# Moving the mask row for keys that do not exist from a TensorE product to a VectorE addition on the bias table

### What is the reference?

```
def swa_mixer(h, w_qkv, q_gain, k_gain, sinks, w_o, rel_bias):
    ...
    scores = jnp.einsum('bnqhgd,bnkhd->bnhgqk', q, kb).astype(jnp.float32) * (HEAD_DIM ** -0.5)
    dist, bucket = _rel_buckets()
    bias = rel_bias.astype(jnp.float32)[bucket]
    ...
    scores = scores + bias
    valid = ((dist >= 0) & (dist < WINDOW))[None] & ((blk > 0) | (kk >= BLOCK))
    scores = jnp.where(valid[None, :, None, None], scores, -jnp.inf)
    ...
    m = jnp.maximum(jnp.max(scores, axis=-1, keepdims=True), sink)
    p = jnp.exp(scores - m)
    denom = jnp.sum(p, axis=-1, keepdims=True) + jnp.exp(sink - m)
```

### What does the change do?

The one-row product, and the two small tiles it reads, are gone. Instead VectorE adds the row to the first 128 columns (`BACK`) of the bias table in place, for four heads at a time, in four instructions of 69 x 512, one in each of the steps m = 3 to 6 of the first down projection. `shift_scores` waits for these instead of for the table's load. ScalarE's two copies that made `beyond` and `ones_r` are gone too.

```diff
-            act.wait_ge(rows_landed, 16)
-            act.activation(beyond[:].rearrange("p (x n) -> p x n", x=2),
-                           rowp[0:1, PR_KEYS:PR_KEYS + WIN].unsqueeze(1).broadcast_to([1, 2, WIN]), ACT.Copy)\
-                .then_inc(beyond_ready, 1)
-            act.activation(ones_r[:], ones[0:1, 0:NQ], ACT.Copy).then_inc(beyond_ready, 1)
...
+            def mask_bias(n):
+
+                four = slice(4 * n, 4 * n + 4)
+                if n == 0:
+                    dve.wait_ge(bias_landed, 16)
+                    dve.wait_ge(rows_landed, 16)
+                table = bias[0:NQ, four, 0:BACK]
+                dve.tensor_tensor(table, table, rowp[0:NQ, PR_KEYS:PR_KEYS + BACK].unsqueeze(1)
+                                  .broadcast_to([NQ, 4, BACK]), ALU.add).then_inc(bias_masked, 1)
+
             for m in range(KT):
                 advance(ahead_of(C_DN0, PAIRS, m))
+                if 3 <= m < 7:
+                    mask_bias(m - 3)
                 dve.wait_ge(chunk_used, last_chunk(C_DN0, PAIRS, m))
                 add_halves(m, A_DN0)
...
-            dve.wait_ge(bias_landed, 16)
+            dve.wait_ge(bias_masked, HEADS // 4)
             shift_scores(0, 0)
...
-                pe.wait_ge(beyond_ready, 2)
                 keys = k_t[:, c].rearrange("p x n -> p (x n)")
                 for i in some:
                     scores_at = ps[0:NQ, S_BANKS[c][i], 0:2 * WIN]
-                    pe.matmul(scores_at, ones_r[0:1, :], beyond[0:1, :], start=True, stop=False)
-                    pe.matmul(scores_at, qt[:, c, i * NQ:(i + 1) * NQ], keys, start=False, stop=True).then_inc(s_full, 1)
+                    pe.matmul(scores_at, qt[:, c, i * NQ:(i + 1) * NQ], keys, start=True, stop=True).then_inc(s_full, 1)
```

More of the change, by code:

```diff
@@ L226, in build @@
         valid_sb = sb("valid_sb", [P, 1])
-        beyond = sb("beyond", [1, 2 * WIN], F32R)
-        ones_r = sb("ones_r", [1, NQ], F32R)
         squares = [sq[:, 0, :], sq[:, 1, :]] + [mix_w[:, i, 0:XW] for i in range(6)]
@@ L319, in build @@
         prod_lo = sem("prod_lo")
-        beyond_ready = sem("beyond_ready")
+        bias_masked = sem("bias_masked")
         kv_zeroed = sem("kv_zeroed")
```

### What did one profiled run look like?

How to read it: one execution, slowest core, us unless ns; L and a number is a source line. 1 busy time by engine, 2 the same in 40 slices (tenths; PEclk the granted TensorE clock), 3 DMA queues, 4 the chain that set the end, 5 groups by cost and what they waited for, 6 DMA issues and landing times. The chain is left out here.

```text
span 477.1 us, 7996 instructions; the slowest of 8 cores (476.0 to 477.1 us)
## 1 busy us (share of the span) xinstructions
PE 461.4 (97%) x2868; PEld 388.6 (81%) x2868; DVE 382.7 (80%) x636; ACT 311.6 (65%) x549; POOL 203.6 (43%) x207
## 2 busy tenths in 40 slices
PE   7899999999999999999999999999999999999995
PEld 7789999999999999999999899994754454555562
DVE  3776769778477899999999976687885788898992
ACT  4755668776345788878787655347652887777870
POOL 0645400555132124656555542145200177777880
PEclk9999999999999999999999999999999999999998
DMA  7899997543697888665666586765554899999980
GB/s 227 291 294 319 224 287 234 191 148 134 167 338 245 243 268 245 207 246 190 222 221 196 203 273 212 231 209 179 166 188 133 259 324 338 336 327 320 335 273 25
DMA packets 34747, 112.90 MB, mean 237 GB/s; under 512 B 3657, under 2 KB 8185, under 8 KB 34707
## 3 DMA queue, kind: packets, MB, share of 16 engines
q1 hardware_dynamic: 32352, 110.30, 71.1%
q10 hardware_dynamic: 2227, 2.03, 2.3%
q0 software_dynamic: 128, 0.05, 0.0%
HBM read 110.92 MB, written 1.45 MB: 236 GB/s over the span
## 5 line engine op out<-in xcount | busy, mean ns | idle before, releaser
L849 DVE TENSOR_TENSOR w_l<-raw_a,w_h 128x1024 fp32r<-128x1024 f32 x127 | 157.5, 1259 | 28.0 <-ACT w_h L592 27.4
L1246 PE MATMUL ps<-hn_s,w_h 128*128 128x392 f32 x480 | 142.5, 366 | 0.4
L592 ACT ACTIVATE w_h<-raw_a 128x1024 fp32r<-128x1024 f32 x127 | 130.5, 1048 | 6.6 <-PE ps L1247 2.6
L1247 PE MATMUL ps<-hn_s,w_l 128*128 128x196 f32 x480 | 121.1, 252 | 0.0
L1247 PEld LDWEIGHTS ps<-hn_s,w_l 128*128 128x128 f32 x480 | 91.7, 191 | 0.0
L1246 PEld LDWEIGHTS ps<-hn_s,w_h 128*128 128x128 f32 x480 | 90.1, 188 | 1.7 <-issue 1.4
L1246 PE MATMUL ps<-act_s,w_h 128*128 128x392 f32 x304 | 89.2, 365 | 1.0 <-DVE w_l L849 0.6
L1247 PE MATMUL ps<-act_s,w_l 128*128 128x196 f32 x304 | 76.7, 252 | 0.0
L849 DVE TENSOR_TENSOR w_l<-raw_b,w_h 128x1024 fp32r<-128x1024 f32 x54 | 66.2, 1248 | 11.2 <-ACT w_h L592 11.1
L522 POOL TENSOR_TENSOR ff_p<-ff_c 128x196 f32<-128x196 f32 x22 | 37.4, 1699 | 56.5 <-ACT ff_c L692 56.5
L1246 PEld LDWEIGHTS ps<-act_s,w_h 128*128 128x128 f32 x304 | 57.1, 188 | 2.1 <-DVE w_l L849 1.1
(11 more groups left out here) (184 smaller groups left out, 798.7 us busy)
## 6 DMA issues: line engine op xcount, KB each, us to landing
raw_a<-stream SPq DMA_DIRECT2D x136, 512.0 KB, 6.3
raw_b<-stream SPq DMA_DIRECT2D x64, 512.0 KB, 6.2
mix_w<-ws_t SPq DMA_DIRECT2D x4, 528.0 KB, 8.0
mix_b<-b_s SPq DMA_DIRECT2D x4, 392.0 KB, 8.9
rel_lines<-line_sb ACTq DMA_DIRECT2D x1, 1138.5 KB, 14.7
h<-x_t SPq DMA_DIRECT2D x2, 520.0 KB, 6.1
bias<-rel_lines ACTq DMA_DIRECT2D x1, 845.2 KB
out<-h SPq DMA_DIRECT2D x2, 138.0 KB
```

Of the source, the lines that this page charges most:

```text
L592: act.activation(halves(c)[0], raw(c), ACT.Copy).then_inc(hi_split, 1)
L849: dve.tensor_tensor(halves(c)[1], raw(c), halves(c)[0].bitcast(F32), ALU.subtract)\
L1246: pe.matmul(both, stat_h, mov, start=start, stop=False)
L1247: return pe.matmul(both[:, 0], stat_l, mov_h, start=False, stop=stop)
```

### What were the times without the change?

| what | before |
|---|---|
| time, median of 3 runs | 479.42 us (479.33 to 479.86) |
| time of the profiled execution | 479.11 us |
| its span on the slowest core | 477.1 us |
| PE busy, whole span | 461.4 us (97%) |
| DVE busy, whole span | 382.7 us (80%) |
| PE / DVE busy from 286 to 312 us (end of the first down projection) | 26.00 / 17.15 us of 26.00 |
| PE / DVE busy from 330 to 352 us (scores and softmax) | 21.92 / 18.76 us of 22.00 |
| PE / DVE busy from 352 to 370 us (output projection) | 17.31 / 11.85 us of 18.00 |
| PE busy and DMA share from 385 to 400 us (second MLP) | 14.94 us of 15.00, 1.00 |

### What was predicted before the run?

The prediction took TensorE to bound the kernel at the scores and in the first down projection; 2.6 us of removed products less 0.6 us of waits gave 2.0 us, so 477.4 us, range 476.2 to 478.9 us.

### What happened to the run time?

The kernel needs nearly the same time, 0.31% less.

| what | before | after |
|---|---|---|
| time, median of 6 runs each | 479.65 us (479.33 to 480.03) | 477.77 us (477.41 to 478.70) |
| ratio, 95% interval | | 0.9969 (0.9959 to 0.9979), 1.5 us (1.0 to 2.0) |
| time of the profiled execution, span of core 1 | 479.11, 477.1 us | 477.41, 474.4 us |
| PE busy, whole span | 461.4 us (97%) | 458.5 us (97%) |
| DVE busy, whole span | 382.7 us (80%) | 384.2 us (81%) |

The kernel is faster, by less than 0.5%: the two medians lie 1.88 us apart, and the ratio, with its interval, says 1.0 to 2.0 us.

A forecast was written before the change was run, and what follows sets the result against it.

The forecast's parts named there:

- What bounds the kernel: Where the score products go, 330 to 352 us: TensorE bounds, busy 21.92 of 22.00 us, and stays packed to the end.
- The price of a product: In the scores: each removed one-row product frees 0.32 us of TensorE's order, eight free 2.6 us.
- the closing up of the score products: In the scores: score products may close up a little, no longer alternating with another kind; no size given.
- The waits: Second group's scores wait some 0.3 us for values VectorE places; another 0.3 us of waits from later softmax to output projection.
- The sum: Whole kernel: 2.6 us less 0.6 of waits gives 2.0 us, so 477.4 us.
- The additions: First down projection: four VectorE additions of 69 x 512, about 0.65 us each, fit idle time and cost nothing at the end.
- The bad case of the forecast: Additions take twice the estimate, stall TensorE 0.8 us in each of four steps; score gain 2.0 us: 480.6 us; slower 0.04.
- The weight loads: Second MLP: loads are started by slots that come free, so they move with the rest although DMA is full.

### Why the prediction came out as it did

The main cause of the outcome: taking eight one-row products out of TensorE's order shortened it by about 3.5 us, and VectorE, which then had no idle time left in the second group of heads, made TensorE wait and so took 1.5 to 1.7 us of that back. With two of VectorE's splits moved behind the first attention outputs (one run), TensorE waited nowhere ahead of the output projection and started it 3.58 us earlier than in the kernel before (19.91 us after the first turning of the keys, which lies just ahead of the scores, against 23.49); in the changed kernel itself it starts 1.90 us earlier (21.59). What remained was 2.04 us in the traces (144.13 to 142.09 us from the first turning of the keys to the end of VectorE's last addition, as medians of the eight cores), and 1.5 us (1.0 to 2.0) in the times.

- **What bounds the kernel.** Forecast: TensorE, packed from the scores to the end. That held for the kernel before: with the products put in a second time it took 1.53 us longer, as much as they added to TensorE's order, eight times 0.18 to 0.19 us. In the kernel after it no longer holds between the second group's scores and the softmax behind them.
- **The price of a product.** Forecast: 0.32 us each, 2.6 us in all, with a little more if the score products closed up. This step failed in size. It read the price off the start of one instruction to the start of the next, and put the closing up of the score products at nearly nothing. Four score products took 4.41 us with the one-row products and 2.65 us without: 0.44 us each, 3.5 us in all, of which some 0.12 us each is the closing up. Issuing each one-row product twice added only 0.18 us a time, so more than half of the price lay in its standing alone between two score products. The period from one pair to the next, with and without, was the quantity to estimate.
- **The waits.** Forecast: 0.3 us for the values that VectorE places and 0.3 us more further on. This failed in size too. The trace shows 1.00 us and 0.29 us of idle time, and the path up to the output projection lost 1.68 us (21.59 against 19.91 us in the kernel where TensorE did not wait there), so that some 0.4 us of the loss does not show as idle time. TensorE came to the values 1.86 us earlier rather than the forecast 1.3, while VectorE's split ahead of them stands where it stood, 14.57 us after the turning of the keys on the profiled core, before (14.56) as after. The kind of wait and its place were right; that it grows with every further gain was not seen. With the values placed ahead of the splits, both waits went and 1.32 us came back at the next thing that TensorE needs of VectorE, with the end at 142.15 us: the wait is the sign, and VectorE's amount of work is the limit, as far as reordering can show it; no run took work off VectorE. With two splits moved further back, TensorE waited 1.86 us at the second softmax and the end came 0.7 us later than in the changed kernel.
- **The sum.** Forecast: 2.6 less 0.6, which is 2.0 us and 477.4 us. Measured: 477.77 us. The sum came out near by luck: two terms were too small by about the same amount, 0.9 us of gain and 0.9 us or a little more of waits.
- **The additions.** Forecast: 0.65 us each, in idle time, no cost. They took 0.68 us each and cost nothing: with them put into the kernel before, the stretch from one step ahead of them to the turning of the keys took 43.52 us, as without, and the rest 144.12 us against 144.13. But the idle time that was read, 1.23 us, stands in front of the second addition and not of the first, which pushed VectorE back by some 0.5 us; the wait of the next step took that up. The bad case of the forecast, a stall in each of the four steps, did not come.
- **The weight loads.** Forecast: they move with the rest. From the start of the output projection to the end the changed kernel takes 120.5 us and the kernel before 120.6; nothing was given back there.

### What carries over to other kernels?

A small product between two larger ones of another kind can cost more than its columns, here 0.44 us against the 0.18 us of a second one beside it: read its price from the period with and without it, not from its own row. When an engine that is full gets work taken away, look at how much idle time the engine beside it has in the same stretch, here 1.66 us; the gain, 1.9 to 2.0 us of 3.5, ended not far beyond it, and in the two orders tried, moving the other engine's pieces about only moved the wait. Work that needs no data of the moment, like a row added to a table, belongs where its engine is idle anyway.

### What did the runs show that was not expected?

TensorE's clock fell to half after short waits in some kernels and not in others. With the one-row products kept for the second group alone, TensorE waited 1.1 us and went on with such a product: the granted clock was 0.50 for about 3 us on cores 0, 4 and 5 and for 10 us on core 6, and the kernel took 480.01 to 483.24 us, more than the kernel before, though it does less work. The changed kernel waits 1.00 us at the same place with full products behind it, and the kernel before has the one-row products without the wait; on all their eight cores the clock is 1.00 from 340 to 360 us. With the values placed ahead of the splits, TensorE waited 1.32 us with split products of the output projection behind it, and there too the clock stayed at 1.00 on all eight cores. With a wait of 1.86 us and no one-row product, four of eight cores fell to 0.50. So the length of the wait alone does not order these cases. These are the two levels, 1.2 and 2.4 GHz, that the Trainium skill names, page "TensorE: Matmul & The Clock Gate", section "What's actually happening"; the trace agrees, with 0.50 and 1.00 and values between them only in stretches that hold both. What decides that one core falls and its neighbour does not was not isolated here.
